# The seam into the up projection: sums inside the last output block, additions by GpSimd, and 29 transposes of the unit matrix

**Profile.** One profiled execution on the slowest core, in us unless ns is written; L12 is line 12 of the kernel. 1 busy time (PEld: TensorE's weight loads), 2 busy tenths in 40 slices (PEclk: granted clock), 3 DMA queues, 4 the chain that ended last, 5 costly groups with the idle time before them and its releaser, 6 DMA issues.

```text
span 1731.2 us, 26802 instructions
## 1 busy us (share of the span) xinstructions
PE 1678.8 (97%) x10194; PEld 1363.8 (79%) x10194; DVE 968.0 (56%) x1426; ACT 429.1 (25%) x711; POOL 1010.6 (58%) x607
## 2 busy tenths in 40 slices
PE   8999999999989999999999999999989899999998
PEld 6888888887755678888888877878878788888887
DVE  6666661227656346666662259986756675655103
ACT  4000000016855321111100031223344333333001
POOL 3666667767577467666677744601105476666674
PEclk9999999999999999999999989999999899999999
DMA  6444443332220034444443322210002133333332
GB/s 215 150 144 142 145 142 115 110 122 85 86 74 2 29 102 156 141 144 142 144 156 109 98 85 73 92 56 3 3 2 86 61 91 96 95 96 97 108 104 91
DMA packets 50383, 172.72 MB, mean 100 GB/s; under 512 B 5728, under 2 KB 8160, under 8 KB 50176
## 3 DMA queue, kind: packets, MB, share of 16 engines
q1 hardware_dynamic: 41328, 141.95, 25.5%
q10 hardware_dynamic: 8976, 29.63, 5.3%
HBM read 169.46 MB, written 2.10 MB: 99 GB/s over the span
## 4 chain that ended last, share of the span: by engine, by line
PE 90%; DVE 4%; ACT 2%; POOL 2%; issue 1%; DMA 1%; ACTq 0%; SPq 0%; DVEq 0%; POOLq 0%
PE banks L628 25%; PE banks L629 24%; PE banks L630 24%; PE banks L1079 4%; POOL prob L557 1%; PE banks L747 1%; PE banks L979 1%; PE banks L659 1%; PE banks L665 1%; PE banks L660 1%; PE banks L965 1%; DMA w_raw<-in_slabs 1%; PE banks L1054 1%; DVE tmp_r L1969 1%; PE banks L950 0%
## 5 line engine op out<-in xcount | busy, mean ns | idle before, releaser
L548 POOL TENSOR_SCALAR w_hi<-w_raw 128x1024 fp32r<-128x1024 f32 x258 | 290.6, 1126 | 640.9 <-DMA w_raw<-in_slabs 561.0
L550 POOL TENSOR_TENSOR w_lo<-w_raw,w_hi 128x1024 fp32r<-128x1024 f32 x258 | 637.9, 2473 | 21.5
L628 PE MATMUL banks<-h_hi,w_hi 128*128 128x512 f32 x1376 | 540.2, 393 | 2.7 <-POOL w_lo L550 2.6
L630 PE MATMUL banks<-h_hi,w_lo 128*128 128x512 f32 x1376 | 535.5, 389 | 0.0
L629 PE MATMUL banks<-h_lo,w_hi 128*128 128x512 f32 x1376 | 535.4, 389 | 0.0
L628 PEld LDWEIGHTS banks<-h_hi,w_hi 128*128 128x128 f32 x1376 | 258.3, 188 | 62.6 <-issue 6.3
L629 PEld LDWEIGHTS banks<-h_lo,w_hi 128*128 128x128 f32 x1376 | 258.3, 188 | 54.4 <-issue 1.7
L630 PEld LDWEIGHTS banks<-h_hi,w_lo 128*128 128x128 f32 x1376 | 258.3, 188 | 54.3
L628 PE MATMUL banks<-act_hi,w_hi 128*128 128x512 f32 (+1 forms) x550 | 209.6, 381 | 0.0
L629 PE MATMUL banks<-act_lo,w_hi 128*128 128x512 f32 (+1 forms) x550 | 209.3, 381 | 0.0
L630 PE MATMUL banks<-act_hi,w_lo 128*128 128x512 f32 (+1 forms) x550 | 209.3, 381 | 0.0
(11 more groups left out here) (370 smaller groups left out, 1894.2 us busy)
## 6 DMA issues: line engine op xcount, KB each, us to landing
w_raw<-in_slabs SPq DMA_DIRECT2D x260, 512.0 KB, 3.5
adaw<-in_ada ACTq DMA_DIRECT2D x48, 512.0 KB, 3.9
relb<-in_relb ACTq DMA_DIRECT2D x8, 256.0 KB, 2.9
out_y<-xT SPq DMA_DIRECT2D x16, 128.0 KB, 1.9
w_raw<-in_slabs SPq DMA_DIRECT2D x4, 256.0 KB, 5.4
xT<-in_x SPq DMA_DIRECT2D x1, 1024.0 KB, 8.9
block<-in_block ACTq DMA_DIRECT2D x1, 704.0 KB, 6.5
xT<-in_x SPq DMA_DIRECT2D x2, 256.0 KB, 4.1
```

The lines of the kernel that those rows point to most:

```text
L548: nc.gpsimd.tensor_scalar(w_hi[:, r, :], w_raw[:, r, :], 1.0, 1.0, ALU.mult, ALU.mult).then_inc(S("w_hi"), 1)
L550: nc.gpsimd.tensor_tensor(w_lo[:, r, :], w_raw[:, r, :], w_hi[:, r, :], ALU.subtract).then_inc(S("w_split"), 1)
L628: mm(out, hi, rhs_hi, start=start, stop=False, skip_group_check=True)
L630: return mm(out, lo, rhs_hi, start=False, stop=stop, skip_group_check=True)
```

**Old kernel.**

| | before |
|---|---|
| median of 3 runs, us | 1736.3 (1733.36 to 1736.31) |
| profiled execution, us | 1733.02 |
| its span, us | 1731.2 |
| mean granted TensorE clock | 0.991 |
| TensorE matmul busy | 1678.8 us, 97% |
| VectorE busy | 968.0 us, 56% |
| ScalarE busy | 429.1 us, 25% |
| GpSimd busy | 1010.6 us, 58% |

**Reference program.**

```python
m = token_mix(h, ...)                    # ends with  concatenate([u, y]) @ w_out
x = x + gt_m * rms_norm(m, mix_post_g)
h = rms_norm(x, ffn_pre_g) * (1.0 + sc_f) + sh_f
f = channel_mix(h, ...)                  # begins with  h @ w_up
x = x + gt_f * rms_norm(f, ffn_post_g)
```

**Patch.** Most of the sums over the features are taken between the matmuls of the last output row; the order of the last row's squares, copy and sums is changed; the last row's gained square is taken straight from the bank. Seven of the eight additions into `xT` are made by GpSimd instead of four. The fifth slab of `up` is split in two halves, and the first half of its product waits for the first half alone; for that the second turn of the loop over `up` is unrolled. TensorE transposes the unit matrix into a bank 5, 9 and 15 times in three places.

```diff
--- before.py
+++ after.py
@@ -345,7 +345,7 @@
 
         both_ms, both_std, both_rs2, both_rs = (small_t[:, 8 + 4 * i:12 + 4 * i] for i in range(4))
         mod_sum = small_t[:, 236:237]
-        pre_ms, pre_std, pre_rs = (small_t[:, 24 + 4 * i:28 + 4 * i] for i in range(3))
+        pre_uu, pre_std, pre_rs = (small_t[:, 24 + 4 * i:28 + 4 * i] for i in range(3))
 
         gain_q = small_t[:, 200:203]
         of_norm, of_gained, of_last = small_t[:, 100:102], small_t[:, 102:104], small_t[:, 104:107]
@@ -457,7 +457,8 @@
 
         pre_sums = [bank[7][:, 0:3 * NT].rearrange("p (t s) -> p t s", t=NT)[:, :, i] for i in range(3)]
 
-        stat_of_m = bank[7][:, 0:4], bank[4][:, 0:4], bank[4][:, 4:8]
+        stat_of_m = bank[7][:, 0:4], bank[4][:, 0:4], bank[5][:, 0:4]
+        pre_ms = bank[4][:, 8:12]
 
 
         def pair_step(t):
@@ -533,9 +534,9 @@
                     if j in Y_BY_VECTOR[half]:
                         sp.wait_ge(S("x_final"), KD + 4 * half + Y_BY_VECTOR[half].index(j) + 1)
                     elif j in Y_BY_PE[half]:
-                        sp.wait_ge(S("x_even"), 4 + Y_BY_PE[half].index(j) + 1)
+                        sp.wait_ge(S("x_even"), 1 + Y_BY_PE[half].index(j) + 1)
                     else:
-                        sp.wait_ge(S("x_odd"), 4 + 4 * half + Y_BY_POOL[half].index(j) + 1)
+                        sp.wait_ge(S("x_odd"), KD - 1 + 4 * half + Y_BY_POOL[half].index(j) + 1)
                     sp.dma_start(y_out[:, j, h], xT[:, j, h]).then_inc(S("y_out"), 16)
             sp.wait_ge(S("y_out"), 16 * 2 * KD)
 
@@ -549,6 +550,16 @@
                 pool.wait_ge(S("w_hi"), n + 1)
                 nc.gpsimd.tensor_tensor(w_lo[:, r, :], w_raw[:, r, :], w_hi[:, r, :], ALU.subtract).then_inc(S("w_split"), 1)
 
+            def split_by_halves(n, r, loads):
+                pool.wait_ge(S(f"w_raw_in{r}"), loads)
+                a, b = slice(0, T), slice(T, SLAB)
+                nc.gpsimd.tensor_scalar(w_hi[:, r, a], w_raw[:, r, a], 1.0, 1.0, ALU.mult, ALU.mult).then_inc(S("first_hi"), 1)
+                pool.wait_ge(S("first_hi"), 3)
+                nc.gpsimd.tensor_tensor(w_lo[:, r, a], w_raw[:, r, a], w_hi[:, r, a], ALU.subtract).then_inc(S("first_split"), 1)
+                nc.gpsimd.tensor_scalar(w_hi[:, r, b], w_raw[:, r, b], 1.0, 1.0, ALU.mult, ALU.mult).then_inc(S("w_hi"), 1)
+                pool.wait_ge(S("w_hi"), n + 1)
+                nc.gpsimd.tensor_tensor(w_lo[:, r, b], w_raw[:, r, b], w_hi[:, r, b], ALU.subtract).then_inc(S("w_split"), 1)
+
             def normalise(t):
                 _, _, L = pair_step(t)
                 pool.wait_ge(S("row_recip"), t + 1)
@@ -558,7 +569,7 @@
 
             def add_mixed():
 
-                for j in range(1, KD, 2):
+                for j in range(1, KD):
                     pool.wait_ge(S("post_t"), j + 1)
                     nc.gpsimd.tensor_tensor(xT[:, j, :], xT[:, j, :], mid_a[:, j, :], ALU.add).then_inc(S("x_odd"), 1)
 
@@ -611,6 +622,8 @@
             for n in range(added * RING, (added + 1) * RING):
                 if n == SLAB_AT["up"] + 4:
                     add_mixed()
+                    split_by_halves(n, n % RING, 16 * (n // RING + 1))
+                    continue
                 split(n, n % RING, 16 * (n // RING + 1))
             with pool.Fori(added + 1, N_SLABS // RING) as i:
                 for r in range(RING):
@@ -630,10 +643,11 @@
                 return mm(out, lo, rhs_hi, start=False, stop=stop, skip_group_check=True)
 
             def product(out, n, r, act_h, act_l, ks=range(KD), first=0, start=True, stop=True, wait_k=None, at_slab=0,
-                        tokens=slice(None)):
-
-
-                pe.wait_ge(S("w_split"), n + 1)
+                        tokens=slice(None), split=True):
+
+
+                if split:
+                    pe.wait_ge(S("w_split"), n + 1)
                 for i, k in enumerate(ks):
                     if wait_k is not None:
                         wait_k(k)
@@ -760,6 +774,11 @@
                             last = mm(out[w * e:w * e + w, P * t:P * t + P], c, ident, start=True, stop=True,
                                       skip_group_check=True)
                 return last
+
+            def keep_busy(out, n):
+
+                for _ in range(n):
+                    nc.tensor.transpose(out[:, 0:P], ident, ident)
 
             def norm_stats(name):
 
@@ -1339,23 +1358,35 @@
                 product(bank[m], at + m, (at + m) % RING, h_hi, h_lo, ks=range(4, 8), start=False, at_slab=4,
                         wait_k=(lambda k: pe.wait_ge(S("mix_split"), k + 1)) if m == 0 else None)\
                     .then_inc(S("slab_done"), 1)
-            for m in range(4, KD):
+            for m in range(4, KD - 1):
                 pe.wait_ge(S("mid_a"), m - 3)
                 product(bank[m % 4], at + m, (at + m) % RING, h_hi, h_lo).then_inc(S("slab_done"), 1)
 
+            pe.wait_ge(S("mid_a"), KD - 4)
+            n = at + KD - 1
+            product(bank[3], n, n % RING, h_hi, h_lo, ks=range(4), stop=False)
+            pe.wait_ge(S("norm_acc"), adds_before("mixpost") + 17)
+            stat(stat_of_m[0], post_sums[0], const("ones"), True, 1)
+            product(bank[3], n, n % RING, h_hi, h_lo, ks=(4, 5), start=False, stop=False, at_slab=4)
             pe.wait_ge(S("norm_acc"), adds_before("mixpost") + 18)
-            stat(stat_of_m[0], post_sums[0], const("ones"), True, 1)
+            stat(stat_of_m[1], post_sums[1], const("ones"), True, 1)
+            product(bank[3], n, n % RING, h_hi, h_lo, ks=(6,), start=False, stop=False, at_slab=6)
+            stat(stat_of_m[2], post_sums[2], const("ones"), True, 1)
+            product(bank[3], n, n % RING, h_hi, h_lo, ks=(7,), start=False, at_slab=7).then_inc(S("slab_done"), 1)
+
+            pe.wait_ge(S("mid_a"), 5)
+            keep_busy(bank[0], 5)
             pe.wait_ge(S("norm_square"), squares_before("mixpost") + 2 * KD - 1)
             stat(stat_of_m[0], post_mm[:, 7, :], const("ones"), False, 1).then_inc(S("norm_stat"), 1)
-            stat(stat_of_m[1], post_sums[1], const("ones"), True, 1)
-            stat(stat_of_m[2], post_sums[2], const("ones"), False, 1)
-            norm_spread("mixpost")
+            pe.wait_ge(S("norm_square"), squares_before("mixpost") + 2 * KD)
+            stat(stat_of_m[1], post_uu[:, 7, :], const("ones"), False, 1).then_inc(S("norm_stat"), 1)
             pe.wait_ge(S("post_xu"), KD)
             stat(stat_of_m[2], post_xu[:, 7, :], const("ones"), False, 1).then_inc(S("norm_stat"), 1)
-            pe.wait_ge(S("norm_square"), squares_before("mixpost") + 2 * KD)
-            stat(stat_of_m[1], post_uu[:, 7, :], const("ones"), False, 1).then_inc(S("norm_stat"), 1)
+            norm_spread("mixpost")
+            keep_busy(bank[0], 9)
             pe.wait_ge(S("norm_rs"), NORMS.index("ffnpre") + 1)
             spread(bank[5], pre_rs, 1).then_inc(S("norm_spread"), 1)
+            keep_busy(bank[0], 15)
             at = SLAB_AT["up"]
 
             def up_pair(i, u):
@@ -1363,12 +1394,19 @@
                     n = 2 * u + m
 
                     pe.wait_ge(S("taps"), i * 4 + (n + 1))
-                    product(bank[n], i * 4 + (at + n), (at + n) % RING, h_hi, h_lo).then_inc(S("slab_done"), 1)
+                    parted = isinstance(i, int) and n == 0
+                    if parted:
+                        pe.wait_ge(S("first_split"), 3)
+                        product(bank[n], at + 4, (at + 4) % RING, h_hi, h_lo, ks=range(4), stop=False, split=False)
+                    product(bank[n], i * 4 + (at + n), (at + n) % RING, h_hi, h_lo, ks=range(4 if parted else 0, KD),
+                            start=not parted, at_slab=4 if parted else 0).then_inc(S("slab_done"), 1)
 
             first(3, at, "ffnpre", lambda n: pe.wait_ge(S("taps"), n + 1))
             pe.wait_ge(S("taps"), 4)
             product(bank[3], at + 3, (at + 3) % RING, h_hi, h_lo).then_inc(S("slab_done"), 1)
-            with pe.Fori(1, KF // 2) as i:
+            up_pair(1, 0)
+            up_pair(1, 1)
+            with pe.Fori(2, KF // 2) as i:
                 up_pair(i, 0)
                 up_pair(i, 1)
             down("down3", 2 * KF, "mid_h", 0, "ffnpost")
@@ -1724,25 +1762,27 @@
             recurrence(1)
             centred(1)
             centred_rs(1)
-            for j in range(KD):
+            for j in range(KD - 1):
                 act.wait_ge(S("slab_done"), SLAB_AT["out2"] + j + 1)
                 if j == 0:
 
                     act.wait_ge(S("mix_split"), 8)
-                if j == KD - 1:
-
-                    f(small_t[:, 254:255], small_t[:, 255:256], ACT.Sqrt)
                 gain = gp["mixpost"][:, j:j + 1]
-                if j < KD - 1:
-
-                    act.wait_ge(S("post_xu"), j + 1)
+                act.wait_ge(S("post_xu"), j + 1)
                 f(post_mm[:, j, :], bank[j % 4], ACT.Square).then_inc(S("norm_square"), 1)
```

(37 more changed lines are left out.)

**Effect.** The kernel needs nearly the same time, 0.15% less.

| | before | with the change |
|---|---|---|
| median, us (20 runs each) | 1735.08 (1731.5 to 1736.72) | 1732.65 (1728.7 to 1734.5) |
| ratio | | 0.9985, 95% interval 0.9979 to 0.9991 |
| span of the profiled execution, us | 1731.2 | 1729.0 |
| mean granted TensorE clock | 0.991 | 0.991 |

The change gains 2.4 us, 0.15%; the interval goes from 1.6 to 3.6 us.

The account below looks back on a forecast made before the run. VectorE and a chain of small operations, not TensorE's matmuls, were taken to bound this stretch. Gains of 0.9 + 1.4 + 1.5 = 3.8 us at best, taken as 3.6, gave 1732.7 us, range 1729.5 to 1736.5.

Parts of the forecast that it names:

- within 0.2%: Whole kernel: time within 0.2% of before, chance 0.45; faster by over 0.2% had 0.48, slower 0.07.
- First row: From last output block's end to the next operand's first row on ScalarE: sums moved into the block, gain 0.9 us.
- The forecast's sum: Last output block to first row: 2.8 us of sums inside the block plus 8.4 behind it, 11.2 against some 12.1.
- the sums' low-clock rate: Behind the last output block: eight one-column matmuls take 1.71 us at half clock against 0.94 before it fell; this goes.
- ScalarE's copy: Ahead of the square root, before the first row: this copy goes from the chain; no separate size given.
- Rows: First to eighth row of next operand: 17.5 us becomes 7 x 2.30 = 16.1 without VectorE's additions, gain 1.4.
- Halves: Fifth slab of `up`: split by halves, the first half comes before TensorE needs it; nearly all of 1.5 us won.
- its way to the other side: Before the rows: transposes don't hold the clock, all 29 delay the chain at 0.28 us each; rows 5 us later, near 1739.

**Why the prediction was right, and which step of it failed.**

The forecast was 1732.7 us, a gain of 3.6 us; measured were 1732.65, and 2.4 us against a before of 1735.08. That the time was met to 0.05 us is luck: the forecast started from a before of 1736.3 us, the median of three runs, which lay 1.2 us above that of twenty, and its gain was 1.2 us too large. The gain, 0.15%, also fell on the side of "within 0.2%", to which the forecast gave a chance of 0.45, against 0.48 for more. In the two traces the gain is 2.72 us, inside the interval of 1.6 to 3.6, and it has three parts. Places below are in us after VectorE's start on the product of row 6 of the output projection, an event that all traces share.

**The main cause** is that less stands between the last output row and the eighth row of the next operand: that row comes 2.29 us earlier (at 32.71 us, before 35.00). 0.89 of it is there at the first row, 1.40 comes between the rows. The slab in halves gives the other 0.4.

**First row, 0.9 us forecast, 0.89 measured; half the reason was wrong.** The forecast's sum held: the last output block grew by 2.76 us (forecast 2.8), and from its end to the first row it is 8.61 us (forecast 8.4), before 12.26. Its reason was that the sums' low-clock rate goes when three of them move into the block. It went only in part: of the three sums left behind the block two took 1.05 and 1.03 us, the last 1.40, and the granted clock was 0.58 on average from 1348 to 1352 us. And the move is worth nothing that shows: with the three sums put behind the block again (and the first five transposes left out) the first row came at 16.73 us against 16.61. What ended earlier is the whole run of sums: its last one ended at 12.06 us, before at 13.76 (1348.88 + 1.85 - 1336.97). Counted from start to start in the two traces, 0.89 of these 1.70 us is a spread that stood ahead of the last two sums and now stands behind them all, 0.54 the three moved sums (3.30 us behind the block, 2.76 inside it), and 0.27 the sums of the last row with the wait for their squares. No run moved the spread alone, nor ScalarE's copy, the forecast's other reason, so these shares are read from the rows and not shown by an experiment. That the 0.9 us was met with half the reason wrong is in part luck.

Half of the 1.70 us was given back: from the end of the last sum to the first row it is 4.55 us, before 3.74. One scaling more stands ahead of the first row (moved behind it, at full clock, the row came at 15.21 us instead of 15.81), and the second spread stands behind nine transposes, so that VectorE waited 0.16 us for it; with the transposes left out it is 4.31. The new order by itself, without transposes, halves and GpSimd's additional additions, brought the seventh slab 1.67 us forward, of which 0.64 is a last sum that still ran at full clock.

**Rows, 1.4 us forecast, 1.40 measured.** The forecast said that without VectorE's additions each row takes 2.30 us. VectorE set the pace: 2.77 us for each step that held an addition, 2.30 for one that did not. Now all seven steps take 2.29 to 2.31. With four additions put back on VectorE, at full clock, the eighth row came 1.66 us later than in a kernel at the same clock without them; 0.84 of it is that the first of the four ran beside one of GpSimd's and took 1.53 us instead of 0.69. GpSimd's seven additions of 1.3 us slowed VectorE nowhere: its scalings stayed at 0.68 and 0.76 us. The Trainium skill, page "SBUF — State Buffer", section "Who interferes with whom", states that a VectorE instruction with at most one SBUF input, outside its two-port modes, does not contend with GpSimd. These scalings read one tile from SBUF and one from PSUM, and the trace agrees.

**Halves, 1.3 to 1.5 us forecast, 0.4 to 0.9 measured: the step that failed.** The forecast was that the fifth slab in halves wins "nearly all of 1.5" and that the next slab's split comes just in time. It came late. Two halves keep GpSimd 4.5 us where one slab took 3.5, and its next split ended 0.9 us (between starts of matmuls) after TensorE wanted it. From the fourth slab to the seventh the kernel before took 18.15 us and the change 17.70; with the slab split whole again it took 18.07 with one wait of 1.47 us. A wait of 1.69 us between starts became two of 0.30 and 0.89.

When the change was executed again the two waits were 0.08 and 0.72, and the stretch took 17.36, 0.34 less. 0.23 of that came ahead of GpSimd's work: the data of the fifth slab let it begin 3.38 us after the fourth slab's first matmul instead of 3.61. The rest goes with a collision: in one trace GpSimd's second copy started at 1378.67, behind a VectorE product of two SBUF tiles at 1378.60, and took 1.10 us; in the other GpSimd came first, took 0.62, and VectorE's product took 1.00 instead of 0.69. From the first half to the end of the sixth slab's split GpSimd took 8.41 us in the one and 8.29 in the other, and 7.50 with the whole slab before. The same section of the page "SBUF — State Buffer" of the Trainium skill says that a VectorE instruction with two SBUF inputs contends with a GpSimd instruction that reads SBUF, and that the order of issue decides who is held up; both traces agree.

**The transposes.** The forecast gave them no gain, and its way to the other side had them delay the rows by 5 us at the low clock. The clock did fall, but the fourteen ahead of the first row took 0.71 and 2.13 us, beside squares and small operations of ScalarE and VectorE. They did not hold the clock in the change's two traces and did in two others of the same sums and transposes; where it stayed up the first row came 0.8 us earlier (15.81 against 16.61). But they brought it back early: with the change the granted clock was 1.00 from 1355.50 us, with nothing but transposes running, and the row's first matmul at 1355.78 took 0.47 us; without transposes that matmul took 0.76, and the clock stayed at 0.50 for over 2.6 us behind its start. Nothing was won by this, as VectorE and not TensorE set the pace of the rows. Nor were they much of a brake: they account for the 0.24 us between 4.55 and 4.31, but with them the last sum had ended at 12.06 us and without them at 12.38, so that the first row came no later (16.61 against 16.69). Its first matmul started 1.0 us after its operand was ready (1355.78 against 1354.76), which TensorE made up, as its nine matmuls take 2.05 us of a step of 2.30. With all 29 left out the ratio to before was 0.9984 (0.9975 to 0.9993), with them 0.9985 (0.9979 to 0.9991): no difference shows, and one under about 2 us (the two intervals together, 0.11%) stays open.

Left open is also why one execution keeps the clock and the next does not; the runs show only that it fell at different places of the same program.

**What to carry to other kernels.**

When a chain of small operations stands between two dense stretches, look first for what waits behind work that it does not need: here a spread that stood ahead of two sums took 0.9 us of the chain, as much as the 0.8 us that a clock at half speed cost at the first row. Splitting one transfer or conversion in halves shortens the first wait but can cost its engine more in all (4.5 us against 3.5 here); if that engine feeds the next step as tightly, the wait comes back one step later, so price the engine's next two jobs and not only the first. Filling TensorE's waits is worth trying only where TensorE sets the pace behind them.

**What the runs showed of the hardware.**

TensorE was busy for 4.00 of 4.00 us with one-column matmuls and 128-column transposes, and its granted clock was 0.58 on average there: it fell from 2.4 to 1.2 GHz all the same. And the moment of the fall moved between executions of the same instructions: in one execution of the change the last sum took 1.40 us, in another 1.55, in two kernels with the same sums and transposes 1.03.

The clock came back to 2.4 GHz while TensorE ran transposes of the unit matrix and no dense matmul yet: it was 1.00 from 1355.50 to 1355.75 us with the change, and the first dense matmul started at 1355.78.

A VectorE addition of two SBUF tiles takes 0.69 us alone. It took 1.53 and 1.17 us where one of GpSimd's had begun 0.30 and 0.64 us ahead of it (with four additions put back on VectorE, and with the order alone), and ended 0.54 us behind GpSimd's both times.
